# Packed diagonal score steps, and K and Q drains shared by VectorE and ScalarE, in a two-branch decoder layer

## The diff under test

A head has 68 steps instead of 80. The 8 diagonal key tiles of a query group, 20 blocks of 128 by 128, are put together into five steps of four blocks (`diag_parts`: key tile, first and last query block, place in the bank), so every exponential is 128x1024. One to four score matmuls a map fill a step. Steps 0, 2 and 3 of the five hold the four blocks to be masked; one of GpSimd's masks then covers two blocks. A K block of the projection takes four steps (pieces of 4, 3 and 1 eighths), a V block three (3, 3 and 2), a Q block three (4 and 4, the third empty); the last piece of a K or V block stands ahead of the step's products, that of a Q block behind them. VectorE drains a K or Q block for the first map; for the second map ScalarE does it (`drain_b`), behind the exponential of the step after the one that ends the block, save for the seven blocks made before the stage, which VectorE drains alone. The gather after a query group and the last part of its closing come at other steps than before.

```diff
@@ -565,43 +566,78 @@
     t_ab = sig('t_ab')
     t_at = sig('t_at')
     BLK = ['k0', 'v0', 'q0', 'k1', 'v1', 'q1', 'k2', 'v2', 'k3', 'v3', 'q2', 'k4', 'v4', 'k5', 'v5', 'q3', 'k6', 'v6', 'k7', 'v7']
-    MEND = (8, 24, 48, 80)
-    FIRST = 54
+    MEND = (5, 18, 39, 68)
+    HS = 68
+    NS = 8 * HS
     UPF = 7
+    BSTART = []
+    for name in BLK:
+        BSTART.append(BSTART[-1] + blen if BSTART else -24)
+        blen = 4 if name[0] == 'k' else 3
+    PIECES = {'k': ((0, 4, 0), (4, 7, 0), (7, 8, 1)), 'v': ((0, 3, 0), (3, 6, 0), (6, 8, 1)), 'q': ((0, 4, 0), (4, 8, 0))}
     def kv(h, b):
-        return 32 * h + sum(1 if x[0] == 'v' else 2 for x in BLK[:b + 1])
+        return 20 * h + b + 1
+    def kb(h, b):
+        return 12 * h + sum(1 for x in BLK[:b + 1] if x[0] != 'v')
     def kvn(h, name):
         return kv(h, BLK.index(name))
-    def blk_at(g):
-        u = g - FIRST + 80
-        return u // 80, u % 80 // 4, u % 4
+    def piece_at(g):
+        for h in (g // HS, g // HS + 1):
+            for b, name in enumerate(BLK):
+                r = g - HS * h - BSTART[b]
+                if 0 <= r < len(PIECES[name[0]]) and h < 8 and (h or b >= UPF):
+                    return (h, b) + PIECES[name[0]][r]
+        return None
     def tile_of(T):
-        n = T % 80
-        m = 0 if n < 8 else 1 if n < 24 else 2 if n < 48 else 3
-        return T // 80, m, n - 4 * m * (m + 1)
+        n = T % HS
+        m = 0 if n < MEND[0] else 1 if n < MEND[1] else 2 if n < MEND[2] else 3
+        return T // HS, m, n - (MEND[m] - 8 * m - 5)
+    def diag_parts(m, d):
+        e = 8 * m
+        return (((e, 0, 4, 0),),
+                ((e + 1, 0, 4, 0),),
+                ((e + 2, 1, 4, 1), (e + 4, 2, 3, 0)),
+                ((e + 3, 1, 3, 1), (e + 5, 2, 3, 0), (e + 6, 3, 4, 3)),
+                ((e + 3, 3, 4, 0), (e + 4, 3, 4, 1), (e + 5, 3, 4, 2), (e + 7, 3, 4, 3)))[d]
+    def parts_of(T):
+        h, m, n = tile_of(T)
+        return ((n, 0, 4, 0),) if n < 8 * m else diag_parts(m, n - 8 * m)
+    def blocks_of(T):
+        return [(i, u, pos + u - u0) for i, u0, u1, pos in parts_of(T) for u in range(u0, u1)]
+    def is_masked(m, i, u):
+        return i == 8 * m + 2 * u
     def last_of(hm):
-        return 80 * (hm // 4) + MEND[hm % 4] - 1
+        return HS * (hm // 4) + MEND[hm % 4] - 1
     def closing_at(g, d):
         for m in range(4):
-            if (g - d) % 80 == MEND[m] - 1 and 0 <= g - d < 640:
-                return 4 * ((g - d) // 80) + m
+            if (g - d) % HS == MEND[m] - 1 and 0 <= g - d < NS:
+                return 4 * ((g - d) // HS) + m
         return None
-    def col0(m, i):
-        return (i - 8 * m) // 2 * 128 if i >= 8 * m else 0
     def masked(T):
-        h, m, i = tile_of(T)
-        return i >= 8 * m and i % 2 == 0
+        h, m, n = tile_of(T)
+        return n - 8 * m in (0, 2, 3)
     def masks_to(T):
         return sum(1 for t in range(T) if masked(t))
+    def uses_end(c):
+        return 68 if c >= 6 else 39 + 4 * c + 4
     def oreg(a, u):
         if u < 3:
...
@@ -695,18 +734,31 @@
             e.wait_ge(m_og.h, 48)
         if kind == 'v':
             if h:
-                e.wait_ge(t_av.h, 80 * (h - 1) + 52 + 4 * c)
+                e.wait_ge(t_av.h, HS * (h - 1) + uses_end(c))
             t_kv.on(e.tensor_copy(out=Vg[:, 4 * c:4 * c + 4, 0:128], in_=bk.rearrange("p (j d) -> p j d", j=4)))
         elif kind == 'k':
             if h:
-                e.wait_ge(t_s.h, 80 * (h - 1) + 52 + 4 * c)
+                e.wait_ge(t_s.h, HS * (h - 1) + uses_end(c))
             t_kv.on(e.tensor_copy(out=KTa[0:64, c * 512:(c + 1) * 512], in_=bk[0:64, :]))
-            t_kv.on(e.tensor_copy(out=KTb[64:128, c * 512:(c + 1) * 512], in_=bk[64:128, :]))
+            if h == 0 and b < UPF:
+                t_kb.on(e.tensor_copy(out=KTb[64:128, c * 512:(c + 1) * 512], in_=bk[64:128, :]))
         else:
             if h:
-                e.wait_ge(t_s.h, 80 * (h - 1) + MEND[c])
+                e.wait_ge(t_s.h, HS * (h - 1) + MEND[c])
             t_kv.on(e.tensor_copy(out=QTa[0:64, c * 512:(c + 1) * 512], in_=bk[0:64, :]))
-            t_kv.on(e.tensor_copy(out=QTb[64:128, c * 512:(c + 1) * 512], in_=bk[64:128, :]))
+            if h == 0 and b < UPF:
+                t_kb.on(e.tensor_copy(out=QTb[64:128, c * 512:(c + 1) * 512], in_=bk[64:128, :]))
+    def drain_b(e, h, b):
+        kind, c = BLK[b][0], int(BLK[b][1])
+        bk = bank(pj_bank(h, b))
+        if kind == 'v':
+            return
+        e.wait_ge(t_pj.h, 20 * h + b + 1)
+        if h:
+            e.wait_ge(t_s.h, HS * (h - 1) + (uses_end(c) if kind == 'k' else MEND[c]))
+        dst = KTb if kind == 'k' else QTb
+        t_kb.on(e.copy(out=dst[64:128, c * 512:(c + 1) * 512], in_=bk[64:128, :]))
     def mlstm_sp(e):
         def keys(j):
...
@@ -1009,11 +1061,15 @@
     def attn_pool(e):
         def mask(T):
-            h, m, i = tile_of(T)
-            c0 = col0(m, i)
-            blk = Pb[T % 3][:, :, c0:c0 + 128]
+            h, m, n = tile_of(T)
+            at = [pos for i, u, pos in blocks_of(T) if is_masked(m, i, u)]
+            blk = Pb[T % 3][:, :, 128 * min(at):128 * max(at) + 128]
+            pattern = [[0, 2], [1, 128]]
+            if len(at) == 2:
+                blk = blk.rearrange("p a (b t) -> p a b t", b=2)
+                pattern = [[0, 2], [0, 2], [1, 128]]
             e.wait_ge(t_e.h, T + 1)
-            t_cm.on(e.affine_select(out=blk, in_=blk, pattern=[[0, 2], [1, 128]], compare_op=ALU.is_ge, fill=0.0, base=0,
+            t_cm.on(e.affine_select(out=blk, in_=blk, pattern=pattern, compare_op=ALU.is_ge, fill=0.0, base=0,
                                     channel_multiplier=-1))
         for h in range(8):
...
-                    mask(80 * h + MEND[m] - 8 + i - 8 * m)
+                for d in (0, 2, 3):
+                    mask(HS * h + MEND[m] - 5 + d)
                 if h < 7:
-                    e.wait_ge(t_s.h, 80 * h + MEND[m])
...
@@ -1034,53 +1090,59 @@
     def attn_pe(e):
         def scores(T):
-            h, m, i = tile_of(T)
-            c0 = col0(m, i)
-            if i == 0:
+            h, m, n = tile_of(T)
+            if n == 0:
                 e.wait_ge(t_kv.h, kvn(h, 'q%d' % m))
+                e.wait_ge(t_kb.h, kb(h, BLK.index('q%d' % m)))
                 e.wait_ge(qaug_ld[m].h, 32 * (h + 1))
-            if i % 4 == 0 and i // 8 == m:
-                e.wait_ge(t_kv.h, kvn(h, 'k%d' % (i // 4)))
+                e.wait_ge(t_kv.h, kvn(h, 'k%d' % (2 * m)))
+                e.wait_ge(t_kb.h, kb(h, BLK.index('k%d' % (2 * m))))
+            if n == 8 * m + 2:
+                e.wait_ge(t_kv.h, kvn(h, 'k%d' % (2 * m + 1)))
+                e.wait_ge(t_kb.h, kb(h, BLK.index('k%d' % (2 * m + 1))))
             if T >= 2:
                 e.wait_ge(t_e.h, T - 1)
             for a in range(2):
                 KTx, QTx = (KTb, QTb) if a else (KTa, QTa)
                 bk = bank(2 * (T % 2) + a)
-                ins = e.matmul(bk[:, c0:512], lhsT=KTx[:, i * 128:(i + 1) * 128], rhs=QTx[:, m * 512 + c0:(m + 1) * 512],
-                               start=True, stop=True)
+                for i, u0, u1, pos in parts_of(T):
+                    ins = e.matmul(bk[:, 128 * pos:128 * (pos + u1 - u0)], lhsT=KTx[:, i * 128:(i + 1) * 128],
+                                   rhs=QTx[:, m * 512 + 128 * u0:m * 512 + 128 * u1], start=True, stop=True)
             t_s.on(ins)
+        def product(T, i, u, pos, first, last):
+            for a in range(2):
+                ins = e.matmul(oreg(a, u), lhsT=Pb[T % 3][:, a, pos * 128:(pos + 1) * 128], rhs=Vg[:, i, 0:129],
+                               start=first and (u < 3 or a == 0), stop=last, skip_group_check=True)
+            return ins
         def products(T):
-            h, m, i = tile_of(T)
-            c0 = col0(m, i)
+            h, m, n = tile_of(T)
             hm = 4 * h + m
-            if i % 4 == 0 and i // 8 == m:
-                e.wait_ge(t_kv.h, kvn(h, 'v%d' % (i // 4)))
+            if n == 8 * m:
+                e.wait_ge(t_kv.h, kvn(h, 'v%d' % (2 * m)))
+            if n == 8 * m + 2:
+                e.wait_ge(t_kv.h, kvn(h, 'v%d' % (2 * m + 1)))
             if T == 0:
                 e.wait_ge(t_kv.h, kv(0, UPF - 1))
                 e.wait_ge(t_one.h, 1)
-            if i == 0 and hm:
+            if n == 0 and hm:
                 e.wait_ge(t_oc.h, 3 * hm - 1)
             e.wait_ge(t_e.h, T + 1)
-            dg = masked(T)
-            u0 = c0 // 128 + (1 if dg else 0)
-            for u in range(u0, 4):
-                for a in range(2):
-                    if i == 0 and hm and u == 3 and a == 0:
-                        e.wait_ge(t_oc.h, 3 * hm)
-                    ins = e.matmul(oreg(a, u), lhsT=Pb[T % 3][:, a, u * 128:(u + 1) * 128], rhs=Vg[:, i, 0:129],
-                                   start=(i == 0 and (u == u0 or (u == 3 and a == 0))), stop=(i == 8 * m + 2 * u + 1),
```

(75 more changed lines are left out.)

## The computation

```python
s = jnp.einsum('bhmqd,bhmkd->bhmqk', qb, k) + bias[None, :, None]   # m: the two maps
s = jnp.where(causal, s, -jnp.inf)
p = jax.nn.softmax(s, axis=-1)
a = p[:, :, 0] - lam_full * p[:, :, 1]
return jnp.einsum('bhqk,bhkd->bhqd', a, vf)
```

## Baseline

| | |
|---|---|
| time, median of 3 runs | 1928.94 us (1928.31 to 1929.44) |
| profiled execution: span of the slowest core | 1938.8 us (cores 1918.0 to 1938.8) |
| its own time beside the span | none recorded other than this span |
| PE busy in the span | 1835.9 us, 95% |
| ACT busy | 1009.1 us, 52% |
| DVE busy | 850.3 us, 44% |
| attention stage: first and last exponential begin | 404.8 and 1200.2 us |
| busy from 600 to 700 us: PE, ACT, DVE | 94.91, 70.83, 47.16 us |
| granted TensorE clock, 600 to 700 us | 1.00 |

### One profiled run, no edit

The page is one execution under the profiler, slowest core; times in us unless marked ns, Lnnn a source line. Parts: engine busy times, 40 slices in busy tenths (PEclk is TensorE's granted clock), DMA queues, the critical chain, the costliest instruction groups (busy, mean ns, idle before and its releaser), DMA issues.

```text
span 1938.8 us, 43299 instructions; the slowest of 8 cores (1918.0 to 1938.8 us)
## 1 busy us (share of the span) xinstructions
PE 1835.9 (95%) x14635; PEld 1153.8 (60%) x14818; DVE 850.3 (44%) x1614; ACT 1009.1 (52%) x1631; POOL 503.8 (26%) x861
## 2 busy tenths in 40 slices
PE   3699999999999999999999999999999999999998
PEld 3577777867676767666666766444444444444443
DVE  5867777754544444444444453211145030312216
ACT  5676666657676767677766766212134203021134
POOL 2256665620201010111110101222202505143240
PEclk9799999999999999999999999999999999999999
DMA  9722431310101010101010010322286622222004
GB/s 252 205 33 38 79 60 30 54 27 7 24 8 21 8 24 8 24 7 21 10 21 10 5 26 15 64 44 44 34 192 144 97 35 44 44 44 44 1 12 163
DMA packets 103523, 97.96 MB, mean 51 GB/s; under 512 B 74936, under 2 KB 75704, under 8 KB 103184
## 3 DMA queue, kind: packets, MB, share of 16 engines
q0 software_dynamic: 22528, 41.74, 14.0%
q1 hardware_dynamic: 80784, 53.44, 10.7%
HBM read 111.97 MB, written 8.39 MB: 62 GB/s over the span
## 4 chain that ended last, share of the span: by engine, by line
PE 87%; DVE 5%; issue 3%; DMA 3%; ACT 1%; SPq 0%; POOL 0%; DVEq 0%; ACTq 0%; POOLq 0%
PE psum L1443 12%; PE psum L1298 12%; PE psum L1455 11%; PE psum L1071 11%; PE psum L1049 11%; PE psum L676 6%; PE psum L673 5%; PE psum L795 5%; PE psum L482 4%; PE psum L1369 3%; PE psum L678 3%; PE psum L812 2%; DMA big<-xl 2%; DMA big<-big 1%; PE psum L1082 1%
## 5 line engine op out<-in xcount | busy, mean ns | idle before, releaser
L1117 ACT ACTIVATE big<-psum 128x1024 bf16<-128x1024 f32 (+3 forms) x640 | 561.8, 895 | 217.9 <-PE psum L1049 138.3
L1071 PE MATMUL psum<-big 128*128 128x129 bf16 x4096 | 331.5, 220 | 0.0
L1071 PEld LDWEIGHTS psum<-big 128*128 128x128 bf16 x4096 | 274.2, 98 | 89.0 <-issue 0.6
L1049 PE MATMUL psum<-big 128*128 128x512 bf16 (+3 forms) x1160 | 313.8, 344 | 11.4 <-ACT big L1117 2.8
L1466 ACT ACTIVATE big<-psum 128x512 f32<-128x512 f32 x128 | 76.4, 597 | 313.4 <-PE psum L1443 304.2
L1492 DVE TENSOR_TENSOR big<-psum,big 128x512 f32<-128x512 f32 x128 | 88.4, 691 | 339.7 <-PE psum L1455 339.7
L1016 POOL TENSOR_SCALAR_AFFINE_SELECT big<-big 128x256 bf16<-128x256 bf16 x128 | 55.7, 435 | 695.5 <-ACT big L1117 695.5
L1443 PE MATMUL psum<-big 128*128 128x512 bf16 x1004 | 225.4, 385 | 1.1
L1298 PE MATMUL psum<-big 128*128 128x512 bf16 x1008 | 223.2, 381 | 0.9
L1455 PE MATMUL psum<-big 128*128 128x512 bf16 x1003 | 220.6, 379 | 1.1
L1418 POOL TENSOR_TENSOR big<-big 128x512 bf16<-128x512 f32 x128 | 133.5, 1044 | 204.0 <-ACT big L1466 203.9
(11 more groups left out here) (141 smaller groups left out, 2184.6 us busy)
## 6 DMA issues: line engine op xcount, KB each, us to landing
big<-xl SPq DMA_DIRECT2D x48, 512.0 KB, 9.6
big<-w POOLq DMA_DIRECT2D x8, 2048.0 KB, 17.3
big<-w_blk POOLq DMA_DIRECT2D x48, 256.0 KB, 6.4
out<-big SPq DMA_DIRECT2D x16, 512.0 KB, 2.6
big<-w_vo POOLq DMA_DIRECT2D x8, 512.0 KB, 11.5
big<-w_am POOLq DMA_DIRECT2D x16, 256.0 KB, 8.3
big<-big SPq DMA_TRANSPOSE x172, 2.4
big<-vb SPq DMA_DIRECT2D x5, 512.0 KB, 9.5
```

Of the source, the lines that this page charges most:

```text
L1049: ins = e.matmul(bk[:, c0:512], lhsT=KTx[:, i * 128:(i + 1) * 128], rhs=QTx[:, m * 512 + c0:(m + 1) * 512], start=True, stop=True)
L1071: ins = e.matmul(oreg(a, u), lhsT=Pb[T % 3][:, a, u * 128:(u + 1) * 128], rhs=Vg[:, i, 0:129], start=(i == 0 and (u == u0 or (u == 3 and a ...
L1117: t_e.on(e.activation(out=Pb[T % 3][:, :, c0:512], in_=psum[:, 2 * (T % 2):2 * (T % 2) + 2, c0:512], func=AF.Exp, scale=0.125))
```

## A guess before measuring

The prediction took TensorE to set the pace through the attention stage, with stalls behind ScalarE's drains added: 1929 + 85 - 12 = 2002 us, range 1950 to 2035, with 0.85 on slower by over 0.2%.

## On the chip

The edit cost 2.6% of the run time.

| | before | after |
|---|---|---|
| time, median | 1928.97 us (1928.31 to 1929.44) | 1979.11 us |
| ratio, 95% interval | | 1.0256 (1.0243 to 1.027) |
| profiled execution: span of the slowest core | 1938.8 us | 1976.7 us |
| first and last exponential begin | 404.8, 1200.2 us | 404.9, 1248.9 us |
| ACT busy, whole span | 1009.1 us | 1044.3 us |

The change made the kernel 50 us slower, nearly all of it in the attention stage: its last exponential begins 48.7 us later. The two spans differ by only 38 us since the profiled execution before was longer behind that stage, 738.6 us against 727.8: from 1400 to 1600 us its granted clock was 0.96, after it was 1.00 from 1448 to 1648 us.

What follows compares the result with a forecast made beforehand.

Steps and rivals of the forecast that it cites:

- TensorE sets the pace, its columns are unchanged, so packing saves it nothing.: Attention stage: 272 blocks of 128 by 128 per head and map in 68 steps, before 80; packing alone saves TensorE nothing.
- Each K block stalls TensorE 0.8 us and each Q block 1.2 us, 85 us in all.: Scores wait for the exponential behind ScalarE's drain: 61 K blocks and 30 Q blocks inside the stage, 49 + 36 = 85 us.
- 0.33: Delay in us from the end of a block's last projection to the start of its drain, taken from VectorE's drain before.
- About 12 us come back.: Net relief in the attention stage: VectorE's halved K and Q drains and shorter diagonal steps, less tighter V drains; 12 us.
- one line of waits, 18.2 us: The projection's waits for VectorE's drains, 18.2 us on one line in 725 us, were to shrink.
- the tighter drain of the V blocks: V blocks have three steps instead of four: their drain has 1.33 us before the next block wants the bank, before 2.2.
- The strongest way to the other side, drains hidden and about 1900 us.: ScalarE's exponentials run ahead, hiding its drains; waits for VectorE go; about 30 us off, 1900 us; faster by over 0.2%: 0.12.
- ScalarE has slack to lose.: Attention stage: a full step takes ScalarE 1.02 us, against 0.88 us on TensorE when no projection piece stands in it.

## Afterwards

### Why the prediction was right in direction and 23 us too high

The cause of the 50 us is where ScalarE's drain stands in ScalarE's order. It is queued ahead of an exponential whose scores are ready, and waits there for a projection that TensorE has not finished; there are two pairs of score banks, so TensorE's scores two steps on wait for that exponential. With the drain moved behind one more exponential, and nothing else changed, the kernel took 1922.5 us instead of 1979.1, 0.5% less than before the change (interval 0.34 to 0.66%). With both halves drained by VectorE and ScalarE only waiting at that place, it took 1963.9 us, 23 us more than the 1941.0 us of the same kernel without that wait. With ScalarE's drain put into the kernel before and nothing else, it took 1968.0 us, 36 us more. So both parts count, the wait and the 0.58 us of work behind it.

- *TensorE sets the pace, its columns are unchanged, so packing saves it nothing.* This held as far as it was tested: with packing, the new cadence and VectorE's drains the kernel took 1941.0 us beside 1931.7 before. The 9 us are more waiting for VectorE (38.0 us on four lines instead of 28.0): 6.7 us of it for the gather after a query group, which the change had put at another step. Packing, the cadence and the place of the gather were not tried apart.
- *Each K block stalls TensorE 0.8 us and each Q block 1.2 us, 85 us in all.* The trace after shows 0.74 and 1.18 us at the two blocks read; for 61 and 30 blocks that is 45 + 35 = 80 us, and the sum of the waits with their hidden part is 82 us. That the sum came so near is luck in part, as two errors cancel in it. The drain began 0.15 us after the Q projection's end by the chain, not 0.33 (the two views of before that the forecast combined give 716.57 - 716.40 = 0.17), and the first pair of scores after the wait takes 0.16 us longer than one in the stream, which the forecast had left out.
- *About 12 us come back.* This is the step that failed, by size: 82 us of stall and 50 us of loss leave 32 us that came back. Named waits for VectorE fell from 28.0 us in 29 waits to 8.0 us in 8. To see the whole, count from the start of each matmul to the start of the next, less the time of its columns, on core 0 before and core 1 after: VectorE's named waits cost 32.8 us before and 9.3 after, 21 short pauses behind a VectorE drain, which the list of waits leaves out, cost 4.6 us before and next to nothing after, and waits for the exponential, now 80.6 us, had cost 1.5. That is 28 us of relief from VectorE and 1.5 us that were no new stall, 29 of the 32. The 20 us that came back beyond the forecast and the 3 us by which the stall was smaller make the 23 us. The forecast had seen this relief but looked at one line of waits, 18.2 us, and set the tighter drain of the V blocks against it. That price did not show: waits for a V drain were 18.0 us before, 18.5 with the new cadence and all drains on VectorE, 5.2 with the drain one exponential later, none in the changed kernel.
- *Why so much came back* is shown only in part. With the packing kept, waits for VectorE were 39.6 us over all lines with all drains on it. With half of K's and Q's on ScalarE, but one exponential later, waits for drains and gather were 21.5 us (8.8 for VectorE, 12.7 for ScalarE's drain). In the changed kernel they were 8.0 us. The first step comes with the halved work of VectorE. The reading that fits the second is that VectorE catches up while TensorE stands waiting for the exponential, so that the new stall covers old ones; no run tests this alone.
- *The strongest way to the other side, drains hidden and about 1900 us.* It did not come about in this order of the work; the slack was there, though. With the drain one exponential later the ratio to before was 0.995, so about 1919 us on the scale of the forecast, a third of the 29 us that this way had promised. That run still had 12.7 us of scores that waited for a K block's drain on ScalarE and 8.8 us of waits for VectorE on two lines.
- *ScalarE has slack to lose.* In the mean it had: 71.58 us busy of 100. What counted was not its share but that the wait stood at its head when TensorE needed the next exponential.

### What to carry to other kernels

Work moved to an engine with idle time is free only if nothing urgent is queued behind its wait. Before giving such an engine a drain, compare when the drain's input is ready with when the next urgent instruction could start, and place the drain behind that one. A new stall may also swallow old ones of another engine (here 21.5 us of waits for drains and gather without it, 8.0 us with it): estimate such terms together, not one by one. And add up the waits for an engine over all its lines, short ones too, before pricing what relief is worth: one line showed 18.2 us here, all of them cost 37 us.

### What the runs showed of the hardware

ScalarE and VectorE read the two halves of one PSUM bank, partitions 64 to 127 and 0 to 63, at the same time (667.74 and 667.76 us), and neither was held up: VectorE's casts of the first map's half took 683 ns in the mean, as in the kernel before, ScalarE's took 581 ns each of 91 times. The Trainium skill (PSUM — Partial Sum Buffer, "PSUM bank collisions raise a hardware error") has it that two engines may use one bank at once if they are in different quadrants of 32 partitions; the trace agrees. The same page of the Trainium skill says that in the same quadrant it is an error; no run here shows that.

Small score matmuls cost very nearly by their columns alone: in the packed diagonal steps the same 1024 columns made of six or eight matmuls took 0.44 and 0.45 us in the chain of the changed kernel (644.37 and 646.03 us), and made of four 0.44 us in the run with the drain one exponential later (658.45 us), against 0.43 us for two. Where a wait came before, it was more: 0.60 us for four (642.57 us).
